# Copies with 16 or more rows outermost, one copy for both parts of a block, and x tiles loaded ahead of tables

### What does this kernel compute?

```python
hn = rmsnorm(x, g_attn)
proj = hn @ w_in            # qa, ka, va (512 each), c_q 256, c_kv 128, k_rope 32
qa, ka = rope(qa), rope(ka) # 8 heads x 64
o_a = dilated_attention(qa, ka, va)      # mixer A, three (window, dilation) patterns
qb = rmsnorm(c_q, g_q) @ w_uq            # low-rank q, 8 heads x (64 + 32 rotary)
kv = rmsnorm(c_kv, g_kv) @ w_ukv         # low-rank keys and values, 8 heads x (64 + 64)
o_b = dense_attention([q_nope, rope(q_rot)], [k_nope, rope(k_rope)], vb)   # mixer B
x = x + concat(rmsnorm(o_a), rmsnorm(o_b)) @ w_o
u = depthwise_conv(rmsnorm(x, g_ffn) @ w_up)
x = x + (silu(u[:, :F]) * u[:, F:]) @ w_down    # F = 2816
y = rmsnorm(x, g_final)
```

### What does the change do?

Scratch copies are rewritten so that the outermost dimension of each has 16 or more rows: mixer A's operands of a head come in 8 copies instead of 5 (OPS_A), those of mixer B in 4 instead of 6 (OPS_B), and the high and low parts lie in one tile. A block is written out by one copy instead of two, after its low part is there, so that each slot's semaphore counts 16 per block instead of 32. The four rotary tables for the transposed q and k are loaded after the last x tile, under a semaphore of their own, and the low-rank weights after x tile 4 (they are split at tiles 5 and 6 instead of 2 and 3); the third weight unit is loaded after x tile 6 instead of 4.

```diff
 V0 = B_BLOCKS + QK_BLOCKS
 BLOCKS = V0 + NT
 SLOTS = 6
-SLOT_SEQ = BLOCKS // SLOTS * 32
+SLOT_SEQ = BLOCKS // SLOTS * 16
 ROPES = 2 + 2 * U_QK
 C_LAST = 5
 
-OPS_A, OPS_B = 5, 6
+OPS_A, OPS_B = 8, 4
 
 PHASES = 4
 ENGINES = 4
...
 
                 sp.dma_start(wst[:], w_in_v[:, :, 3 * WA:3 * WA + RQ]).then_inc(s_wst, 16)
                 sp.dma_start(xt[1][:], x_v[row + 1]).then_inc(s_x[1], 16)
-                sp.dma_start(cos_tb[:], cos_bt).then_inc(s_inw, 16)
-                sp.dma_start(sin_tb[:], sin_bt).then_inc(s_inw, 16)
-                sp.dma_start(cos_ta[:], cos_at).then_inc(s_inw, 16)
-                sp.dma_start(sin_ta[:], sin_at).then_inc(s_inw, 16)
-
             load_first(0)
             sp.dma_start(idn[:], ident).then_inc(s_idn, 16)
             load_input_weights(0)
...
 
 
                 await_(sp, s_out, s * (16 * NT) + ONE)
-                sp.dma_start(uq_st[:], w_uq.rearrange("(k p) n -> p k n", p=P)).then_inc(s_bw, 16)
-                sp.dma_start(ukv_st[:], w_ukv).then_inc(s_bw, 16)
                 sp.dma_start(glora[:, 0:RQ], g_q.partition_broadcast(P)).then_inc(s_inw, 16)
                 sp.dma_start(glora[:, RQ:RC], g_kv.partition_broadcast(P)).then_inc(s_inw, 16)
 
...
                         await_(sp, s_wlo, s * U_ALL + 1)
                         sp.dma_start(wst[:, :, 0:KV_COLS], w_in_v[:, :, 3 * WA + RQ:3 * WA + RC + ROT]).then_inc(s_wst, 16)
                     if t == 4:
+                        sp.dma_start(uq_st[:], w_uq.rearrange("(k p) n -> p k n", p=P)).then_inc(s_bw, 16)
+                        sp.dma_start(ukv_st[:], w_ukv).then_inc(s_bw, 16)
+                    if t == 6:
                         load_unit(2)
-
-                def write_block(i, hi_to, lo_to, rows=P):
-                    for part, to, ready in ((0, hi_to, s_bhi), (1, lo_to, s_blo)):
-                        await_(sp, ready, s * BLOCKS + i + 1)
-                        sp.dma_start(to, block_slot(i)[0:rows, part, :].bitcast(F32)).then_inc(s_sl[i % SLOTS], 16)
+                for table, values in ((cos_tb, cos_bt), (sin_tb, sin_bt), (cos_ta, cos_at), (sin_ta, sin_at)):
+                    sp.dma_start(table[:], values).then_inc(s_tab, 16)
+
+                def write_block(i, d, rows=P):
+
+                    await_(sp, s_blo, s * BLOCKS + i + 1)
+                    sp.dma_start(d.rearrange("a p n -> p a n"),
+                                 block_slot(i)[0:rows].bitcast(F32)).then_inc(s_sl[i % SLOTS], 16)
 
                 def write_values(i, d_v, t):
 
                     to = d_v.rearrange("(h p) (t c) -> p h t c", p=P, c=P)
                     await_(sp, s_blo, s * BLOCKS + i + 1)
-                    for a in range(2):
-                        h = slice(a * HEADS // 2, (a + 1) * HEADS // 2)
-                        sp.dma_start(to[:, h, t, :], v_parts(i)[:, h, :].bitcast(F32)).then_inc(s_sl[i % SLOTS], 16)
+                    sp.dma_start(to[:, :, t, :], v_parts(i).bitcast(F32)).then_inc(s_sl[i % SLOTS], 16)
 
                 def blocks_written(n):
 
                     for i in range(n - SLOTS, n):
-                        await_(sp, s_sl[i % SLOTS], s * SLOT_SEQ + 32 * (i // SLOTS + 1) + ONE)
+                        await_(sp, s_sl[i % SLOTS], s * SLOT_SEQ + 16 * (i // SLOTS + 1) + ONE)
 
                 def load_a(h):
                     e, rows = h % 2, slice(h * 32, (h + 1) * 32)
-                    sp.dma_start(q2[e][:].bitcast(F32), d_qa[:, :, rows, :]).then_inc(s_opa[e], 16)
                     for a in range(2):
-                        half = slice(a * HA, (a + 1) * HA)
-                        sp.dma_start(khh[e][half].bitcast(F32), d_ka[0, :, rows, :]).then_inc(s_opa[e], 16)
-                        sp.dma_start(kll[e][half].bitcast(F32), d_ka[1, :, rows, :]).then_inc(s_opa[e], 16)
+                        for r in range(2):
+                            to = slice(a * HA + r * 32, a * HA + (r + 1) * 32)
+                            sp.dma_start(q2[e][to].bitcast(F32), d_qa[a, r, rows, :]).then_inc(s_opa[e], 16)
+                            sp.dma_start(k2[e][to].bitcast(F32),
+                                         d_ka[:, r, rows, :].rearrange("a p n -> p a n")).then_inc(s_opa[e], 16)
 
                 def load_b(h):
-                    e, rows = h % 2, slice(h * 16, (h + 1) * 16)
-                    for a, (q, k) in enumerate(((qh, kh), (ql, kl))):
-                        nope = slice(h * HA, (h + 1) * HA)
-                        sp.dma_start(q[e][0:HA].bitcast(F32), d_qn[a, nope, :]).then_inc(s_opb[e], 16)
-                        sp.dma_start(q[e][HA:HB].bitcast(F32), d_qr[a, :, rows, :]).then_inc(s_opb[e], 16)
-                        sp.dma_start(k[e][0:HA].bitcast(F32), d_kn[a, nope, :]).then_inc(s_opb[e], 16)
+                    e, nope = h % 2, slice(h * HA, (h + 1) * HA)
+                    sp.dma_start(qb[e][0:HA].bitcast(F32), d_qn[:, nope, :].rearrange("a p n -> p a n")).then_inc(s_opb[e], 16)
+                    sp.dma_start(kb[e][0:HA].bitcast(F32), d_kn[:, nope, :].rearrange("a p n -> p a n")).then_inc(s_opb[e], 16)
+                    for r in range(2):
+                        to = slice(HA + r * 16, HA + (r + 1) * 16)
+                        sp.dma_start(qb[e][to].bitcast(F32),
+                                     d_qr[:, r, h * 16:(h + 1) * 16, :].rearrange("a p n -> p a n")).then_inc(s_opb[e], 16)
 
                 def load_shared_keys(e):
-                    for a, k in enumerate((kh, kl)):
-                        sp.dma_start(k[e][HA:HB].bitcast(F32), d_kr[a]).then_inc(s_opb[e], 16)
+                    sp.dma_start(kb[e][HA:HB].bitcast(F32), d_kr.rearrange("a p n -> p a n")).then_inc(s_opb[e], 16)
 
                 def load_values(v2, d_v, h, landed):
                     sp.dma_start(v2[h % 2][:].rearrange("p t c -> p (t c)").bitcast(F32),
...
                 for hf in range(2):
                     i, tok = hf * B_HALF, slice(hf * HALF, (hf + 1) * HALF)
                     for r in range(2):
-                        write_block(i + r, d_qr[0, r, :, tok], d_qr[1, r, :, tok])
+                        write_block(i + r, d_qr[:, r, :, tok])
                     for j in range(4):
                         ch = slice(j * P, (j + 1) * P)
-                        write_block(i + 2 + j, d_qn[0, ch, tok], d_qn[1, ch, tok])
+                        write_block(i + 2 + j, d_qn[:, ch, tok])
                     for j in range(4):
                         ch = slice(j * P, (j + 1) * P)
-                        write_block(i + 6 + j, d_kn[0, ch, tok], d_kn[1, ch, tok])
-                    write_block(i + 10, d_kr[0, :, tok], d_kr[1, :, tok], ROT)
+                        write_block(i + 6 + j, d_kn[:, ch, tok])
+                    write_block(i + 10, d_kr[:, :, tok], ROT)
                     for t in range(4):
                         write_values(i + 11 + t, d_vb, 4 * hf + t)
                     if hf == 0:
...
                     for hf in range(2):
                         i, tok = B_BLOCKS + 4 * u + 2 * hf, slice(hf * HALF, (hf + 1) * HALF)
                         for r in range(2):
-                            write_block(i + r, d[0, r, ch, tok], d[1, r, ch, tok])
+                            write_block(i + r, d[:, r, ch, tok])
                             if (u, hf, r) == (2, 0, 0):
                                 blocks_written(B_BLOCKS + 8)
                                 load_a(0)
...
 
 
                 def passes_a(e, q, k):
-                    return [(q2[e][:, q], khh[e][:, k]), (q2[e][:, q], kll[e][:, k])]
+                    return [(q2[e][:, q], k2[e][:, 0, k]), (q2[e][:, q], k2[e][:, 1, k])]
 
                 def passes_b(e, q, k):
-                    return [(qh[e][0:HB, q], kh[e][0:HB, k]), (qh[e][0:HB, q], kl[e][0:HB, k]),
-                            (ql[e][0:HB, q], kh[e][0:HB, k])]
+                    return [(qb[e][0:HB, 0, q], kb[e][0:HB, 0, k]), (qb[e][0:HB, 0, q], kb[e][0:HB, 1, k]),
+                            (qb[e][0:HB, 1, q], kb[e][0:HB, 0, k])]
 
                 def operands_a(e, h):
                     pe.wait_ge(s_opa[e], (s * (HEADS // 2) + h + 1) * (16 * OPS_A))
 
                 def operands_b(e, h):
-                    pe.wait_ge(s_opb[e], s * (16 * (HEADS // 2 * OPS_B + 2)) + (h + 1) * (16 * OPS_B) + 32)
+                    pe.wait_ge(s_opb[e], s * (16 * (HEADS // 2 * OPS_B + 1)) + (h + 1) * (16 * OPS_B) + 16)
 
                 mixer_a = (passes_a, v2_a, operands_a, s_va)
                 mixer_b = (passes_b, v2_b, operands_b, s_vb)
...
                     rms(16 + 2 * t, 1, RQ, s_cstd)
                     rms(17 + 2 * t, 1, RKV, s_cstd)
 
-                    if t in (2, 3):
+                    if t in (5, 6):
                         act.wait_ge(s_bw, (s * 2 + 2) * 16)
-                        (act.copy(uq_hi[:], uq_st[:]) if t == 2 else act.copy(ukv_hi[:], ukv_st[:])).then_inc(s_bwh, 1)
```

(18 more changed lines are left out.)

### Where does the old version spend its time?

The page is one execution under the profiler, slowest core; times in us unless marked ns, Lnnn a source line. Parts: engine busy times, 40 slices in busy tenths (PEclk is TensorE's granted clock), DMA queues, the critical chain, the costliest instruction groups (busy, mean ns, idle before and its releaser), DMA issues.

```text
span 3168.6 us, 45401 instructions
## 1 busy us (share of the span) xinstructions
PE 2951.3 (93%) x16368; PEld 2567.4 (81%) x16368; DVE 1767.0 (56%) x2376; ACT 1234.8 (39%) x2037; POOL 0.2 (0%) x4
## 2 busy tenths in 40 slices
PE   7867899999999999999988588999999999999998
PEld 7656789998988888888786477899999888888887
DVE  4633677776455454444556246777764544544455
ACT  5312667675222222222343036676753322222223
POOL 0000000000000000000000000000000000000000
PEclk9988999999999999999989898999999999999999
DMA  4735223211021111112227352232210211111122
GB/s 145 252 115 150 84 78 106 70 54 61 7 80 46 53 53 46 41 51 67 88 94 269 118 147 76 78 104 63 67 54 12 71 51 46 60 40 46 46 67 100
DMA packets 221596, 258.06 MB, mean 81 GB/s; under 512 B 22048, under 2 KB 171424, under 8 KB 221472
## 3 DMA queue, kind: packets, MB, share of 16 engines
q1 hardware_dynamic: 221472, 256.44, 25.5%
HBM read 192.95 MB, written 63.44 MB: 81 GB/s over the span
## 4 chain that ended last, share of the span: by engine, by line
PE 78%; SPq 7%; DMA 7%; issue 3%; DVE 3%; ACT 2%; DVEq 0%; ACTq 0%
PE pair L488 65%; PE pair L656 5%; DMA kll<-d_ka 5%; PE pair L632 3%; PE pair L634 3%; SPq L335 3%; SPq L336 2%; DMA wst<-in_w_in 2%; SPq L315 1%; PE pair L644 1%; PE pair L493 1%; SPq L332 1%; DVE x L1436 0%; ACT at_hi L822 0%; ACT junk L813 0%
## 5 line engine op out<-in xcount | busy, mean ns | idle before, releaser
L488 PE MATMUL pair<-at_hi,wu_hi 128*128 128x512 f32 x1408 | 549.0, 390 | 5.7 <-DVE at_lo L1128 5.2
L488 PE MATMUL pair<-at_hi,wu_lo 128*128 128x512 f32 x1408 | 548.3, 389 | 0.0
L488 PE MATMUL pair<-at_lo,wu_hi 128*128 128x512 f32 x1408 | 548.2, 389 | 0.0
L1291 DVE TENSOR_TENSOR pt_lo<-pair,pt_hi 128x512 fp32r<-128x512 f32 x512 | 330.1, 686 | 167.3 <-ACT pt_hi L950 166.9
L950 ACT CAST pt_hi<-pair 128x512 fp32r<-128x512 f32 x512 | 275.9, 589 | 169.0 <-PE pair L656 161.2
L488 PEld LDWEIGHTS pair<-at_hi,wu_hi 128*128 128x128 f32 x1408 | 264.7, 188 | 61.7 <-DVE at_lo L1128 5.7
L488 PEld LDWEIGHTS pair<-at_lo,wu_hi 128*128 128x128 f32 x1408 | 264.6, 188 | 55.0
L488 PEld LDWEIGHTS pair<-at_hi,wu_lo 128*128 128x128 f32 x1408 | 264.6, 188 | 55.0
L1436 DVE TENSOR_TENSOR x<-pair,x 128x1024 f32<-128x1024 f32 x176 | 215.1, 1223 | 167.2 <-PE pair L488 167.2
L940 ACT ACTIVATE prob<-pair,mx 128x1024 f32<-128x1024 f32 x256 | 289.4, 1131 | 2.0 <-DVE mx L1270 2.0
L488 PE MATMUL pair<-wd_hi,h_hi 128*128 128x512 f32 x704 | 274.2, 390 | 1.2 <-DVE x L1436 1.2
(11 more groups left out here) (167 smaller groups left out, 5680.7 us busy)
## 6 DMA issues: line engine op xcount, KB each, us to landing
ust<-in_w_up SPq DMA_DIRECT2D x88, 512.0 KB, 3.8
ust<-in_w_down SPq DMA_DIRECT2D x44, 512.0 KB, 4.1
wst<-in_w_in SPq DMA_DIRECT2D x15, 1024.0 KB, 5.9
xt<-in_x_seqs SPq DMA_DIRECT2D x18, 512.0 KB, 3.4
d_qn<-slot SPq DMA_DIRECT2D x32, 256.0 KB, 4.0
d_kn<-slot SPq DMA_DIRECT2D x32, 256.0 KB, 3.7
d_vb<-slot SPq DMA_DIRECT2D x32, 256.0 KB, 3.9
d_qa<-slot SPq DMA_DIRECT2D x32, 256.0 KB, 2.4
```

The lines of the kernel that those rows point to most:

```text
L488: mm = pe.matmul(dst, lhs, rhs, start=(i == 0), stop=(i == n - 1))
L1291: dve.tensor_tensor(pt_lo[t // 2 % 2][dst], bank(4 + hb).rearrange("p (k n) -> p k n", k=4), pt_hi[t // 2 % 2][dst].bitcast(F32), ALU.subt ...
```

### How fast was the old version?

| | |
|---|---|
| time before, median of 3 | 3168.8 us (3166.62 to 3173.24) |
| the profiled execution's own time | 3170.39 us |
| its span in the trace | 3168.6 us |
| TensorE matmuls (PE) busy | 2951.3 us, 93% |
| VectorE (DVE) busy | 1767.0 us, 56% |
| ScalarE (ACT) busy | 1234.8 us, 39% |
| DMA engines, mean busy share | 25.5% |
| chain that ended last, by engine | PE 78%, SPq 7%, DMA 7%, issue 3%, DVE 3%, ACT 2% |

### What was expected?

TensorE was taken to bound the kernel, idle only where data come late. Gains of 73 + 46 + 12 less 5 made 126 us, so 3043 us, and 3040 us with a head stage without stalls; range 3018 to 3075 us.

### What happened to the run time?

The edit saved 4.8% of the run time.

The kernel after takes 3015.67 us (median of 4 runs, 3014.74 to 3017.74) against 3168.41 us, a ratio of 0.9517 (95% interval 0.9500 to 0.9533): 152.7 us less. Its profiled span is 3016.0 us against 3168.6 us, so the two traces hold the whole difference.

The account below looks back on a forecast made before the run.

Parts of the forecast that it names:

- The direction: Whole kernel: faster than before with chance 0.95, within 0.2% with 0.02, slower with 0.03.
- the mechanism: Mixer A's operand copies, two rows outermost at some 50 GB/s, hold the queue and cause both largest groups of waits.
- The wait for the value weights: Second half of the value weights: 79.4 us of TensorE waiting falls to 6 us, a gain of 73 us.
- Mixer A: Twelve waits for key operands, 48.9 us: 1.5 MB a head takes 5 to 8 us and hides, gaining 46 us.
- a head stage without stalls: Beyond the summed terms it gives a little more, taking the forecast from 3043 to 3040 us.
- The start: Waits for x tiles (15.6 us) and the second weight unit: 12 us gained, nearly all in the first sequence.
- the later tables: Tables loaded after the last x tile, with some 15 us of matmuls still ahead: no wait expected.
- One copy for both parts of a block: Stage that writes blocks: copying only once the low part is ready frees slots later, costing 5 us.

### Why the prediction came out some 24 us too long

The prediction was 3040 us in a range of 3018 to 3075 us; the measured time is 3015.67 us. The direction and the mechanism held; the time ended 2.3 us below the range.

**The main cause.** The copies that bring mixer A's operands of a head back from DRAM had two rows outermost and ran on 2 of the 16 DMA engines at 52 GB/s. With 32 rows outermost the DMA engines are busy to a share of 1.03 at 236 GB/s. Put alone into the kernel before, the new copies take the time from 3172.0 to 3028.78 us, 143.2 us less, where the whole change brought 152.7. Giving the key copies alone two rows outermost again, at the same number, size and bytes, makes the kernel after 84.8 us slower.

**The wait for the value weights: right.** Forecast was a gain of 73 us, since the weight copy stood behind 3 MB of narrow copies. The stage in front of the products with the value weights is 73.6 us shorter, and 4.2 of 79.4 us of waiting are left (6 were forecast).

**Mixer A: the term that was mis-sized.** Forecast was a gain of 46 us, the 48.9 us of waiting for keys less 3, with some 3 us more for a head stage without stalls. The products with the value weights had no part in the sum. Measured were 61.0 us in mixer A and 4.6 us in those products. No wait for keys is left, and idle time in mixer A fell by 49.6 us over both sequences. The other 11.4 us, and the 4.6, are busy time: the same matmuls took less of it. So the step that failed is the price of the slow matmuls behind a wait: 3 us were allowed, and 16 us of busy time went with the waits. Most of it is matmuls that ran at a lower clock right after a wait. TensorE's rows of the kernel before, after its wait of 40 us, show it (start us, us of one, idle before):

```profile
251.34 0.80 PE L488 MATMUL pair<-wv_hi,at_hi 128*128 128x512 f32 x1 [40.11 <-DVE wv_lo L1148]
251.93 0.63 PE L488 MATMUL pair<-wv_lo,at_hi 128*128 128x512 f32 x1
252.36 0.63 PE L488 MATMUL pair<-wv_hi,at_lo 128*128 128x512 f32 x1
...
256.84 0.39 PE L488 MATMUL pair<-wv_hi,at_lo 128*128 128x512 f32 x1
257.07 0.40 PE L488 MATMUL pair<-wv_hi,at_hi 128*128 128x512 f32 x1
```

The granted clock in two stretches of that kernel, at the end of that wait and in the first matmuls after it:

```profile
216.00:251.00 35.00, 0.00 (x0) 0.00 (x0) 2.01 (x1) 1.90 (x1) 0.00 (x0) 0.50 0.42 138
251.30:254.00 2.70, 2.66 (x6) 2.15 (x7) 2.67 (x5) 0.00 (x0) 0.00 (x0) 0.50 0.00 0
```

A matmul starts every 0.43 us at a clock of 0.50 (1.2 GHz) and every 0.23 us once the clock is at 1.00 (2.4 GHz). The Trainium skill ("TensorE: Matmul & The Clock Gate", "Part 1: The HAM clock gate (the "warmup" mystery)") says that the throttled state is the default and that activity releases it; these rows agree. In mixer A of the kernel before, first sequence, three stretches stood at 0.50:

```profile
344.80:358.50 13.70, 3.68 (x13) 3.30 (x14) 1.31 (x3) 0.00 (x0) 0.00 (x0) 0.50 0.15 62
409.70:413.10 3.40, 3.40 (x15) 3.12 (x15) 1.31 (x3) 0.37 (x1) 0.00 (x0) 0.50 0.23 84
464.30:467.70 3.40, 3.40 (x18) 3.32 (x17) 1.31 (x3) 0.89 (x2) 0.00 (x0) 0.50 0.17 67
```

TensorE worked 10.5 us in them, and at 0.43 us instead of 0.23 about half of that is lost, an estimate of 5 us from these rows. Over both sequences TensorE worked 23.1 us at 0.50 in the kernel before and 6.9 us in the kernel after, so some 8 of the 11.4 us are the clock's by the same estimate. The first matmuls with the value weights worked 4.8 and 5.2 us at 0.50 in the kernel before, which gives 5 us for the 4.6. Where the other 3 us of mixer A's busy time come from was not shown.

The clock of 0.95 over mixer A stood in the profile before, as a warning and not as the price: 5% of its 188 us of matmuls would be some 9 us a sequence, and 5.25 and 6.12 us were measured, since about half of the time at 0.50 was idle.

**The start: right in size, wrong in place.** Forecast were 12 us less of waiting for x tiles and for the second weight unit, nearly all in the first sequence. The stages are 15.4 us shorter, 8.2 at the first start and 7.2 where the second sequence begins. Nearly half lay in the second sequence, where the low-rank weights alone had stood ahead of the x tiles, so that the size came out near was in part luck. The wait for x tiles stayed (15.6 to 15.1 us); the second weight unit came earlier (6.4 to 1.0 us of waiting). TensorE's wait for that unit in the kernel before:

```profile
PE pair L488 <- DVE wc_lo L1148: 6.4, 2, 4.4
```

Putting the old order back costs 13.4 us by the medians, and in its trace 4.7 us at the first start and 6.9 us at the second. So 3.5 us of the first 8.2 are not the order's. They are busy time, 58.51 against 55.04 us for the same stretch of matmuls, and the granted clock differs with it: from the first product with the weights loaded at the start to the first low-rank product it was 0.94 in the kernel before, and 1.00 with the old order put back as well as in the kernel after (a row of each, in this order):

```profile
19.00:80.40 61.40, 58.51 (x460) 58.04 (x461) 34.11 (x78) 33.75 (x92) 0.00 (x0) 0.94 0.26 86
```

```profile
18.80:76.90 58.10, 55.04 (x461) 54.57 (x462) 34.05 (x78) 33.57 (x92) 0.00 (x0) 1.00 0.27 90
```

```profile
15.40:72.20 56.80, 55.45 (x462) 55.29 (x462) 34.43 (x78) 33.83 (x92) 0.00 (x0) 1.00 0.40 137
```

Why the clock fell in the one and not in the other stays open. No wait for the later tables arose, as forecast.

**One copy for both parts of a block: a cost forecast, none found.** Forecast were 5 us of loss, because a block's slot comes free only after its low part is written. The stage takes 1.4 us more over both sequences. The kernel before with the new operand copies alone (3028.78 us) and the kernel after with the old order at the start (3029.1 us) differ only in the block writing and in mixer B's copies, and agree within the spread of their runs, some 5 us. The copies of 512 KB land in 6.3 us instead of 4.0 for 256 KB, at nearly the same rate in the stage (284 against 295 GB/s).

**The sum.** The gain forecast was 73 + 46 + 12 - 5 = 126 us, with 3 us more for mixer A. Measured by stages: 73.6 + 61.0 + 4.6 + 15.4 - 1.4 = 153.2 us, less 0.6 in the rest. Of the 24 us that were missed, 13 are busy time behind the waits (16, of which 3 were allowed for). The keys' wait (49.6 us of idle time gone instead of 46), the start and the blocks make some 3 to 4 us each.

### What carries over to other kernels?

Watch the mean busy share of the DMA engines while a copy runs alone: here 0.13 was two of sixteen engines, and turning the loops of the same copies brought it to 1.0. That speeds up the copy and all that stands behind it. Where a wait of the engine that bounds the kernel is taken away, price the slow matmuls behind it too: here about half of TensorE's busy time in the stretches at a granted clock of 0.50. A narrow copy also holds up wide ones, so the wait can show where nothing narrow is waited for: the largest here, 79.4 us, was for weights that came by a wide copy.

### What was not expected of the hardware?

With two rows outermost, k copies of the same bytes cost more than their own transfer was estimated to. With 2 MB of them ahead of the weights TensorE waited 66.4 us for the value weights, where 3 MB of narrow copies had cost 79.4 us and wide ones 4.2. In mixer A TensorE waited 12.5 us for keys, where an estimate of 22 us of copies per head of 23.3 us had left room. The clock's return was the second: after 40 us of idle time matmuls were slow from 251.34 to about 256 us, and the stage ran 2.2 us longer for it than in the kernel after.
